# One dense piece per pair instead of two, and the next pair's scores moved ahead, in the attention stage of a transformer block

### Which function is being tuned?

```python
def hybrid_mixer(h, rel_bias, w_in, w_out, ...):
    proj = h @ w_in
    att_in, gmlp_in, ssm_in = jnp.split(proj, [D_ATT_IN, D_ATT_IN + D_GMLP_IN], axis=-1)
    ...
    o_att = nsa_attention(q, k_cmp, v_cmp, k_slc, v_slc, k_win, v_win, gates, rel_bias, ...)
    o_gmlp = gmlp_spatial_gating(gmlp_in, ...)
    o_ssm = mamba2_ssd(ssm_in, ...)
    return jnp.concatenate([o_att, o_gmlp, o_ssm], axis=-1) @ w_out

# in nsa_attention, for each block of 128 queries:
p_s = masked_softmax(jnp.einsum('bgiqd,bgqkd->bgiqk', qb, k_sel) + bias_s, (dist_s >= 0)[:, :, None])
o_s = jnp.einsum('bgiqk,bgqkd->bgiqd', p_s, v_sel)
p_w = masked_softmax(jnp.einsum('bgiqd,bgkd->bgiqk', qb, kb) + win_bias, win_mask & (pos_w >= 0)[None, :])
o_w = jnp.einsum('bgiqk,bgkd->bgiqd', p_w, vb)
return gb[..., 0:1] * o_c + gb[..., 1:2] * o_s + gb[..., 2:3] * o_w
```

### What was edited?

All pieces of a pair are planned for its first half step, and the second has a room of 0. A piece isn't given to a half step in which the tile two before it ends (both use one PSUM bank, which is evacuated a half step later). TensorE does no dense piece in the second half step. The scores of a pair's first branch are issued one turn of the loop earlier, between the second branch's turn and its values.

```diff
@@ dense_plan
     for r in room:
         given += r * scale
         here = []
-        while at < len(pieces) and spent + pieces[at][1] / 2 <= given:
+        while r and at < len(pieces) and spent + pieces[at][1] / 2 <= given and (pieces[at][0][0] - 2, DT) not in [(n, end) for n, _, end in here]:
             spent += pieces[at][1]
             here.append(pieces[at][0])
             at += 1
@@ mixer1_attend
-    plan = dense_plan(tiles, [10.0 - 1.2 * (i + 1) for i, _ in pairs for b in range(2)])
+    plan = dense_plan(tiles, [room for i, _ in pairs for room in (20.0 - 2.4 * (i + 1), 0.0)])
@@ mixer1_attend, TensorE
+            scores(0)
             for p in range(N + 1):
-                if p < N:
-                    scores(2 * p)
                 if p >= 1:
                     turn(2 * p - 2)
                 dense(2 * p)
@@
                 if p >= 1:
                     values(2 * p - 2)
                     turn(2 * p - 1)
-                dense(2 * p + 1)
+                if p + 1 < N:
+                    scores(2 * p + 2)
                 if p == N - 1:
                     first_compression(range(PAIRS // 4))
                 if p == N:
```

### What did one profiled run look like?

One profiled execution on the slowest core, in us unless ns is written; L12 is line 12 of the kernel. 1 busy time (PEld: TensorE's weight loads), 2 busy tenths in 40 slices (PEclk: granted clock), 3 DMA queues, 4 the chain that ended last, 5 costly groups with the idle time before them and its releaser, 6 DMA issues. The chain is left out here.

```text
span 3560.5 us, 44792 instructions
## 1 busy us (share of the span) xinstructions
PE 3488.5 (98%) x18516; PEld 2841.4 (80%) x18516; DVE 1985.9 (56%) x2961; ACT 1203.6 (34%) x1890; POOL 149.7 (4%) x212
## 2 busy tenths in 40 slices
PE   9999999999999999999999999999999999999999
PEld 6878877688888888877688887888888878788887
DVE  5665676775466755676763366665423376652233
ACT  3222334622233223334532234633322254332222
POOL 1110100001000100100000001000000000000000
PEclk9999999999999999999999999999999999999999
DMA  7764331245343654331243342211233222123322
GB/s 275 231 195 116 98 101 48 89 158 189 120 154 113 216 168 120 97 98 48 90 129 118 102 140 51 76 46 62 83 96 119 99 61 72 37 67 106 95 96 88
DMA packets 438048, 397.84 MB, mean 112 GB/s; under 512 B 53780, under 2 KB 390276, under 8 KB 437845
## 3 DMA queue, kind: packets, MB, share of 16 engines
q1 hardware_dynamic: 413028, 310.53, 29.0%
q0 software_dynamic: 24816, 84.45, 7.0%
HBM read 390.14 MB, written 4.78 MB: 111 GB/s over the span
## 5 line engine op out<-in xcount | busy, mean ns | idle before, releaser
L175 PE MATMUL m_ps<-m_h_high,ffn_w_high 128*128 128x512 f32 x2064 | 806.7, 391 | 2.5 <-DVE ffn_w_low L182 2.5
L177 PE MATMUL m_ps<-m_h_high,ffn_w_low 128*128 128x512 f32 x2064 | 803.5, 389 | 0.0
L176 PE MATMUL m_ps<-m_h_low,ffn_w_high 128*128 128x512 f32 x2064 | 803.2, 389 | 0.0
L175 PEld LDWEIGHTS m_ps<-m_h_high,ffn_w_high 128*128 128x128 f32 x2064 | 387.5, 188 | 84.2 <-issue 3.7
L177 PEld LDWEIGHTS m_ps<-m_h_high,ffn_w_low 128*128 128x128 f32 x2064 | 387.4, 188 | 81.0
L176 PEld LDWEIGHTS m_ps<-m_h_low,ffn_w_high 128*128 128x128 f32 x2064 | 387.6, 188 | 79.3
L1058 ACT ACTIVATE ffn_sil<-m_ps 128x512 f32<-128x512 f32 x132 | 79.0, 599 | 1083.3 <-PE m_ps L177 1083.3
L175 PE MATMUL m_ps<-ffn_w_high,ffn_hid_high 128*128 128x512 f32 x1056 | 411.6, 390 | 0.0
L177 PE MATMUL m_ps<-ffn_w_high,ffn_hid_low 128*128 128x512 f32 x1056 | 410.9, 389 | 0.0
L176 PE MATMUL m_ps<-ffn_w_low,ffn_hid_high 128*128 128x512 f32 x1056 | 410.9, 389 | 0.0
L182 DVE TENSOR_TENSOR ffn_w_low<-m_raw,ffn_w_high 128x2048 fp32r<-128x2048 f32 (+1 forms) x138 | 296.3, 2151 | 121.3 <-ACT ffn_w_high L1052 117.3
(11 more groups left out here) (511 smaller groups left out, 5407.3 us busy)
## 6 DMA issues: line engine op xcount, KB each, us to landing
m_raw<-in_ffn_w SPq DMA_DIRECT2D x176, 512.0 KB, 4.8
ffn_rows<-in_ada_w POOLq DMA_DIRECT2D x128, 512.0 KB, 5.0
ffn_rows<-in_ffn_w SPq DMA_DIRECT2D x88, 512.0 KB, 3.6
m_raw<-in_w_in SPq DMA_DIRECT2D x32, 1024.0 KB, 5.4
m_raw<-in_ffn_w_gate SPq DMA_DIRECT2D x44, 512.0 KB, 3.8
m_raw<-in_ffn_w_up SPq DMA_DIRECT2D x44, 512.0 KB, 4.8
ffn_rows<-in_ffn_w_down SPq DMA_DIRECT2D x44, 512.0 KB, 3.3
m_raw<-in_w_out SPq DMA_DIRECT2D x24, 512.0 KB, 4.6
```

Of the source, the lines that this page charges most:

```text
L175: pe.matmul(out, sh, mh, start=first, stop=False, skip_group_check=True)
L176: pe.matmul(out, sh, ml, start=False, stop=False, skip_group_check=True)
L177: return pe.matmul(out, sl, mh, start=False, stop=last, skip_group_check=True)
```

### How long did it take before?

| | |
|---|---|
| median of 3 runs | 3560.31 us (3557.62 to 3561.92) |
| the profiled execution | 3562.29 us, span 3560.5 us |
| PE busy | 3488.5 us, 98% of the span |
| PEld busy | 2841.4 us, 80% |
| DVE busy | 1985.9 us, 56% |
| ACT busy | 1203.6 us, 34% |
| granted TensorE clock, mean | 0.995 of full speed |

### Faster or slower?

The kernel needs nearly the same time, 0.43% more.

The kernel after takes 3575.49 us (median of 5 runs, 3571.65 to 3577.9). Beside it the kernel before took 3558.26 us (median of 5, 3557.38 to 3561.92). The ratio is 1.0043, with a 95% interval of 1.0032 to 1.0054: the change costs 17.2 us by the medians, and 11 to 19 us by the interval. The profiled execution took 3577.9 us. The work is the same: 18516 matmuls in both.

What follows compares the result with a forecast made beforehand. TensorE was taken to bound the attention stage: 32 us of uncovered copy waits in both layers, less about 10 us coming back, made it about 22 us slower, 3582 us, with 3565 to 3597 us in 8 of 10 cases.

Steps and rivals of the forecast that it cites:

- the largest term: Attention stage: TensorE's uncovered wait for ScalarE's copy ahead of the second branch's values, 16 us per layer, 32 in both.
- a cost that had no term: VectorE's convolutions, all in the first half step, may delay some score biases; no size given.
- 16 us less 5 us: Per layer: 16 us of copy wait laid open, less the returning waits and switches, together about 10 us in both layers.
- TensorE bounds the stage, so what counts is where it waits: Attention stage: TensorE waits only a few microseconds per layer; time changes where it waits, sixteen pairs per layer, two layers.
- The copy's wait is laid open, 16 us per layer: Second branch's values: the copy they need follows the exponentials; 4 x (1.3 + 1.3 + 0.9 + 0.5) = 16 us per layer.
- The moved scores are the only cover left: Between second branch's turn and values: only the next pair's scores replace the dense piece, 0.70 us (two blocks), 1.13 (four).
- About 10 us come back: 3.7 us of waits per layer and a little for each switch: Attention stage: the copy and evacuation waits mostly go, plus one switch per pair, perhaps 0.1 us; about 10 us, both layers.
- the 0.1 us for one switch between dense and attention work: TensorE, each pair: one switch between dense and attention work goes, saving perhaps 0.1 us.
- VectorE's convolutions all fall into the first half step; no term of its own: VectorE, first half step: all convolutions there may delay some score biases; given no size in the sum.
- The strongest way to the other side: Attention stage: merged piece saves 10 us, little is laid open, about 3552 us; chance of faster by over 0.2%: 0.12.

### Why was the prediction right?

The kernel was forecast to be 22 us slower, at 3582 us; it is 17.2 us slower, at 3575.49 us. The main cause is shown. The merged dense piece no longer stands between the second branch's turn and its values. ScalarE's copy, which those values need, comes behind its exponentials, and TensorE waits for it: 9.2 us per layer against 2.0 us. With the copy put ahead of the exponentials and everything else as in the changed kernel, the time was 3558.41 us, 17 us less, and no wait for that copy was left on TensorE's matmuls. The same reordering in the kernel before gained only 6.4 us (3552.06 us). So about 11 of the 17 us are the late copy that the change uncovered; the other 6 us remain between the two kernels when both have the copy early (point 5).

The mechanism was right. That the total came so near is partly luck: the largest term was more than twice too large, and a cost that had no term made up for a part of it. In the first layer, whose stage became 7.2 us longer, the trace gives these parts, each the kernel after less the kernel before, which add up to within 0.2 us. The wait for the copy ahead of the second branch's values rose by 7.0 us and other waits for it by 0.2 us, and the wait for the bias rose by 2.7 us. The evacuation's wait of 1.7 us went, and the booked busy time fell by 1.2 us (171.4 to 170.2 us). The forecast had 16 us less 5 us.

1. *TensorE bounds the stage, so what counts is where it waits.* Right. Its busy time in the whole execution stayed (3488.5 and 3487.6 us) while the span grew by 15.6 us. Its three waits that changed add up to 8.2 us per layer: for the copy 2.0 to 9.2, for the bias 0.7 to 3.4, for an evacuation 1.7 to 0.

2. *The copy's wait is laid open, 16 us per layer.* The mechanism was right and the size was too large: this is the term that was mis-sized. Ahead of the second branch's values the wait was 8.4 us per layer, 14 waits of about 0.6 us, where it had been 1.4 us. For pairs with four key blocks the sum had 0.5 us each; two show 0.53 us and the last two, ahead of which products of other work stand, none. For three it had 0.9 us each; the four show 0.59, 0.59, 0.38 and 0.86 us. For two key blocks it had 1.3 us each; the four show 0.65, 0.66, 0.44 and 0.88 us. For one block, taken to be like two, it had 1.3 us each; the four show 0.71, 0.71, 0.50 and 0.35 us. With two blocks the copy ended 3.12 us after the scores began (539.69 + 0.35 - 536.92), not 3.64 us as in the one pair that was read from the kernel before. In that pair VectorE had begun the bias half a microsecond later, behind an operation of the dense projection, and each reading was carried over to four pairs.

3. *The moved scores are the only cover left.* Right, and they are worth a lot. With the scores put back, and the pieces still merged, the copy's wait was 21.7 us per layer and the kernel took 3598.34 us.

4. *About 10 us come back: 3.7 us of waits per layer and a little for each switch.* Not as forecast. The evacuation's 1.7 us did go. The copy's 2.0 us belong to a total that rose. No run shows the 0.1 us for one switch between dense and attention work; what the trace has is the booked busy time, 1.2 us less per layer in spite of the lower clock of point 6. A gain was there in another place than the sum had it: with the scores moved alone, and two dense pieces as before, the kernel took 3550.9 us against 3560.3 us. The stage became 4.1 us shorter per layer; TensorE's named waits explain 1 us of that, and 2.7 us are time that the trace books as busy (171.4 to 168.6 us for the same matmuls). So short waits can hide in the booked busy time, as the prediction allowed. Which matmuls they stand ahead of stays open.

5. *VectorE's convolutions all fall into the first half step; no term of its own.* This left out a real term. The moved scores waited 3.4 us per layer for the second branch's bias, 2.51 us of it in one place, behind two convolutions in a row. With the copy ahead of the exponentials in both kernels, so that the copy drops out, the merged kernel was still 6.4 us slower (3558.41 against 3552.06 us, each good to about 3 us), and its wait for the bias was 3.5 us per layer longer (4.1 against 0.6), 7 us in two layers. The sizes agree, but a part may be clock, and it is not shown by taking the wait away: with the convolutions moved to the second half step the same pile stood ahead of the first branch's bias (a wait of 2.05 us there), and the kernel took 3578.53 us.

6. *The clock had no term.* After the wait of 2.51 us the granted clock was 0.57 of full speed over the next 4 us in the first layer; in the second it was 0.50 and 0.67 from 1600 to 1608 us. Worked out from these windows, that is an estimated 1.7 and 3.3 us away (4 x 0.43, and 4 x (0.50 + 0.33)). The difference of 1.6 us is also that between the two layers: their stages became 7.2 and 8.8 us longer. In all it is no clear loss: the kernel before has such a dip of its own behind this stage in the second layer (0.50 and 0.67 from 1756 to 1764 us), where the kernel after has none, and the mean granted clock of an execution was 0.993 to 0.996 in the five runs of the kernel after and 0.994 to 0.997 in 21 of the kernel before. A granted clock of 0.50 is the 1.2 GHz level, and full speed is 2.4 GHz; 0.57 and 0.67 are means over 4 us. The Trainium skill, "TensorE: Matmul & The Clock Gate", section "What's actually happening", names these two levels and says that activity releases the lower one. The trace agrees in the levels, and this dip came behind 4 us with 1.49 us of work; the dip of the kernel before came behind 4 us in which the trace books 3.60 us as busy, so booked busy time alone does not tell when the clock falls.

So the errors were of opposite sign: the 16 us per layer of added copy waits came to 7 us, and the bias waits, 2.7 us more per layer, were left out, with the clock behind them. The strongest way to the other side, that the merged piece saves its 10 us and little is laid open, did not come true: merging the pieces costs about 25 us where the scores are moved (3575.49 against 3550.9 us) and 40 us where they are not (3598.34 against 3558.44 us).

### What carries over to other kernels?

When independent work on the bounding engine is merged into longer pieces, look at each dependence that a removed piece had covered, and add up the full path of the engine that must answer, with what stands ahead in its own queue. Here one such gap was opened fourteen times per layer, and the cure was in the other engine's order, worth 17 us in the kernel after and 6 us in the kernel before: the short copy that the bounding engine waits for goes ahead of the long work that nobody waits for yet. And when two edits come together, time each alone: here the moved scores alone saved 9.4 us and the merging alone cost 40 us, and since the moved scores cover a part of what the merging lays open, the two together cost 17 us and not 31. The two edits that gained alone, the moved scores and the early copy, were not run together.

### What did the runs show that was not expected?

Two tiles that end in the same merged piece also bunch their follow-up work on another engine. VectorE was busy for 3.86 of 4 us in the stretch in which TensorE waited 2.51 us for it, though over the whole span VectorE is busy for only 56%. To move the bunch to the other half step of the loop only changed which operation stood behind it.

The Trainium skill, "TensorE: Matmul & The Clock Gate", section "Architectural detail: the array is 16× 32×32, not 1× 128×128", says that ScalarE and VectorE take their queues strictly in order. The trace of the kernel after agrees for ScalarE: at 624.1 us the turned probabilities were ready, and ScalarE's copy of them began at 625.08, behind an exponential that began at 624.38.
